# MLP0's first product as seven products of half blocks, with S5's preparation cut into pieces beside it

## The edit

With pairs of hidden blocks as a 2x2 of 128 columns by two halves of the width (512 each), and the tokens as a 2x2 of two halves of the width by 256 tokens, the first product is now done by seven products in place of eight. Each is four matmuls of 256 tokens. VectorE makes four sums of the pair's weights (128x512 each) two pairs ahead, four sums of the tokens (128x1024 each) once, and adds the products together out of PSUM with seven additions of 128x256. ScalarE copies one quarter out and does the positive part and the square, which VectorE did. Two sets of three banks alternate. S5's parameters, poles and powers, which VectorE did in three blocks, are spread over pairs 3 to 7 of the first half; its ends and from_state blocks are built further ahead of the place where TensorE uses them; the powers of two move behind the second half's pairs. Constants that are dead by then share one buffer with the sums. The core of the diff:

```diff
+    PAIRS = 8
+    ENDS_AT, LAGS_AT = (1, 4), (3, 6)
+    ENDS_BUILT_AT, FROM_BUILT_AT = (0, 3, 6), (1, 5)
+    S5_BLOCKS = ({0: 6, 1: 13, 2: 19, 3: 27}, {6: 3, 7: 11})
+
...
+    def mlp0_bank(s, t):
+
+        return ((2, 0, 1, 3), (4, 5, 2, 3))[s][t]
+
...
+    def tensor_mlp0_pairs(self, T, half):
+
+        first_pair = lambda p: (half, p) == (0, 0)
+
+        def product(bank, place, lhs, rhs, user):
+            out = self.ps[:, bank, place * N_LAT:(place + 1) * N_LAT]
+            for k in range(4):
+                ins = self.mm(T, out, lhs[:, k, :], rhs[:, k, :], k == 0, k == 3)
+            if user:
+                ins.then_inc(self.sem("psum_for_" + user), 1)
+
+        def free(bank):
+            T.engine.wait_ge(*T.freed(bank))
+
+        def tokens(p, j):
+            if first_pair(p):
+                T.engine.wait_ge(self.sem("token_sums"), T.due("token_sums"))
+            return self.mlp0_token_sum(j)
+
+        def weights(p, j, w):
+            T.engine.wait_ge(self.sem("down_sums"), T.due("down_sums"))
+            return self.mlp0_weight_sum(p, j, w)
+
+        def fourth(p, w):
+            a = 3 * (p % 2)
+            free(a)
+            product(a, 0, w[:, 4:8, P:2 * P], tokens(p, 3), "vector")
+            T.hand([a], "vector")
+
+        h, last = self.hT, None
+        for p in range(self.PAIRS):
+            a, b, c = (3 * (p % 2) + j for j in range(3))
+            slot = self.tile_opens(T) if p else self.tile_begins(T)
+            w = self.ring[:, slot, :].rearrange("p (k n) -> p k n", n=256)
+            free(a)
+            product(a, 0, w[:, 0:4, 0:P], h[:, 0:4, 0:N_LAT], None)
+            product(a, 1, w[:, 4:8, 0:P], h[:, 4:8, 0:N_LAT], "scalar")
+            T.hand([a], "vector")
+            if p:
+                fourth(p - 1, last)
+                T.first = True
+            free(b)
+            product(b, 0, weights(p, 0, w), tokens(p, 0), None)
+            product(b, 1, weights(p, 1, w), tokens(p, 1), "vector")
+            T.hand([b], "vector")
+            self.tensor_mlp0_beside(T, half, p, 0)
+            free(c)
+            product(c, 0, weights(p, 2, w), h[:, 4:8, N_LAT:TOK], None)
+            product(c, 1, weights(p, 3, w), tokens(p, 2), "vector")
+            T.hand([c], "vector")
+            self.tensor_mlp0_beside(T, half, p, 1)
+            last = w
+        fourth(p, last)
+
+    def tensor_mlp0_beside(self, T, half, p, late):
+
+        if half == 0:
+            if late and p < 2:
+                self.tensor_gate(T, 0, [(5, p)], [6, 7])
+            if late and p == 3:
+                self.tensor_s5_turn_a(T)
+            if late and p in (4, 5):
+                for n in (2 * p - 8, 2 * p - 7):
+                    self.tensor_s5_turn_c(T, n)
+            return
+        at = p if late else p - 1
+        if at in self.ENDS_AT:
+            for m in ((0, 1) if late else (2, 3)):
+                self.tensor_s5_ends(T, 4 + self.ENDS_AT.index(at), m)
+        if late and p in self.LAGS_AT:
+            self.tensor_s5_lags(T, 4 + self.LAGS_AT.index(p))
+
...
+    def vector_mlp0_token_sum(self, V, j):
+
+        first, second = self.hT[:, 0:4, 0:N_LAT], self.hT[:, 0:4, N_LAT:TOK]
+        third, fourth = self.hT[:, 4:8, 0:N_LAT], self.hT[:, 4:8, N_LAT:TOK]
+        sums = [self.mlp0_token_sum(i) for i in range(4)]
+        in0, in1 = ((second, first), (fourth, sums[0]), (fourth, second), (third, sums[1]))[j]
+        V.engine.tensor_tensor(sums[j], in0, in1, ALU.subtract).then_inc(self.sem("token_sums"), 1)
+        V.engine.wait_ge(self.sem("token_sums"), V.due("token_sums"))
+
+    def vector_mlp0_weight_sum(self, V, half, p, j):
+
+        tile = self.mlp0_tiles[half] + p
+        if j == 0:
+            V.engine.wait_ge(self.sem(f"slot{tile % SLOTS}_loaded"), 16 * (tile // SLOTS + 1))
+        w = self.ring[:, tile % SLOTS, :].rearrange("p (k n) -> p k n", n=256)
+        first, second = w[:, 0:4, 0:P], w[:, 0:4, P:2 * P]
+        third, fourth = w[:, 4:8, 0:P], w[:, 4:8, P:2 * P]
+        sums = [self.mlp0_weight_sum(p, i, w) for i in range(4)]
+        in0, in1 = ((second, fourth), (sums[0], first), (third, sums[1]), (first, second))[j]
+        V.engine.tensor_tensor(sums[j], in0, in1, ALU.subtract if j else ALU.add).then_inc(self.sem("down_sums"), 1)
+        V.engine.wait_ge(self.sem("down_sums"), V.due("down_sums"))
+
+    def vector_mlp0_pairs(self, V, half):
+
+        def add(out, bank, place, other, name="vector_step"):
+            V.engine.tensor_tensor(out, self.ps[:, bank, place * N_LAT:(place + 1) * N_LAT], other, ALU.add)                .then_inc(self.sem(name), 1)
+            V.engine.wait_ge(self.sem(name), V.due(name))
+
+        def quarters(p):
+            return [self.h1T[:, f, o:o + N_LAT] for f in (2 * p, 2 * p + 1) for o in (0, N_LAT)]
+
+        def lower_left(p):
+            left = quarters(p)[2]
+            V.engine.wait_ge(self.sem("psum_for_vector"), V.due("psum_for_vector"))
+            add(left, 3 * (p % 2), 0, left, "vector_released")
+            V.engine.sem_inc(self.sem("hidden_summed"), 1)
+
+        def weight_sums(p):
+            for j in range(4):
+                self.vector_mlp0_weight_sum(V, half, p, j)
+
+        def taken():
+            V.engine.wait_ge(self.sem("psum_for_vector"), V.due("psum_for_vector"))
+
+        for p in range(self.PAIRS):
+            a, b, c = (3 * (p % 2) + j for j in range(3))
+            upper_left, upper_right, left, right = quarters(p)
+            V.engine.wait_ge(self.sem("quarter_copied"), V.due("quarter_copied"))
+            add(upper_left, a, 1, right, "vector_released")
+            if p:
+                lower_left(p - 1)
+            taken()
+            add(upper_right, b, 1, right)
+            taken()
+            add(left, c, 1, upper_right)
+            add(upper_right, b, 0, upper_right)
+            add(right, b, 0, left, "vector_released")
+            add(upper_right, c, 0, upper_right, "vector_released")
+            V.engine.sem_inc(self.sem("hidden_summed"), 1)
+            if p + 2 < self.PAIRS - 1:
+                weight_sums(p + 2)
+            if p == self.PAIRS - 2:
+                weight_sums(p + 1)
+            self.vector_mlp0_beside(V, half, p)
+        lower_left(p)
+
+    def vector_mlp0_beside(self, V, half, p):
+
+        if half == 0:
+            if p == 0:
+                self.vector_norm_scales(V, 1, 0)
+            if p == 3:
+                self.vector_s5_turned_a(V)
+                self.vector_s5_angles(V)
+            if p in (4, 5):
+                for n in (2 * p - 8, 2 * p - 7):
+                    self.vector_s5_turned_c(V, n)
+            if p == 4:
+                self.vector_s5_poles(V)
+            if p == 5:
+                self.vector_s5_powers(V, range(2, 5))
+            if p == 6:
+                self.vector_s5_powers(V, range(5, CL + 1))
+            if p == 7:
+                self.vector_s5_scaled_b(V)
+                self.vector_s5_powers_for_ends(V)
+            return
+        if p in self.ENDS_BUILT_AT:
+            self.vector_s5_ends(V, 4 + self.ENDS_BUILT_AT.index(p))
+        if p in self.FROM_BUILT_AT:
+            self.vector_s5_from_state(V, 4 + self.FROM_BUILT_AT.index(p))
+
+    def scalar_mlp0_pairs(self, A, half):
+
+        def squared(f):
+            row = self.h1T[:, f, :]
+            A.engine.wait_ge(self.sem("hidden_summed"), A.due("hidden_summed"))
+            A.engine.activation(row, row, ACT.Relu).then_inc(self.sem("scalar_step"), 1)
+            A.engine.wait_ge(self.sem("scalar_step"), A.due("scalar_step"))
+            A.engine.activation(row, row, ACT.Square).then_inc(self.sem("hidden_tiles"), 1)
+            A.engine.wait_ge(self.sem("hidden_tiles"), A.due("hidden_tiles"))
+
+        for p in range(self.PAIRS):
+            A.engine.wait_ge(self.sem("psum_for_scalar"), A.due("psum_for_scalar"))
+            A.engine.copy(self.h1T[:, 2 * p + 1, N_LAT:TOK], self.ps[:, 3 * (p % 2), 0:N_LAT]).then_inc(self.sem("quarter_copied"), 1)
+            A.engine.wait_ge(self.sem("quarter_copied"), A.due("quarter_copied"))
+            if p:
+                squared(2 * p - 2)
+                squared(2 * p - 1)
+            if half == 0 and p < 2:
+                self.scalar_gate_rows(A, (p,), [6, 7, 6, 7])
+                if p:
+                    self.scalar_gates_done(A)
+            if half == 0 and p == 3:
+                self.scalar_s5_parameters(A)
+            if half and p - 1 in self.ENDS_AT:
+                self.scalar_s5_build_ends(A, 4 + self.ENDS_AT.index(p - 1), (2, 3))
+            if half and p in self.ENDS_AT:
+                self.scalar_s5_build_ends(A, 4 + self.ENDS_AT.index(p), (0, 1))
+            if half and p in self.LAGS_AT:
+                self.scalar_s5_build_lags(A, 4 + self.LAGS_AT.index(p))
+        squared(2 * p)
+        squared(2 * p + 1)
+
...
     def tensor_mlp0(self, T):
         h1 = self.h1T
         for half in range(2):
```

(200 more changed lines are left out.)

## What the kernel has to compute

```python
def squared_relu_mlp(h, w1, w2):                 # h 512 x 1024, w1 1024 x 4096, w2 4096 x 1024
    return jnp.square(jax.nn.relu(h @ w1)) @ w2
...
x = x + mod_l[:, 5] * squared_relu_mlp(h_l, mlp_w1[l], mlp_w2[l])
xc = xc + mod_c[5] * squared_relu_mlp(h_c, mlp_w1[l], mlp_w2[l])
```

```python
dt = jnp.exp(f(log_dt))[:, None]
a_bar = jnp.exp(dt * a)                          # poles; their powers 2..8 are needed too
b_bar = ((a_bar - 1) / a)[..., None] * lax.complex(f(b_re), f(b_im))
```

## Where the time went without the edit

| | before |
|---|---|
| time, median of 3 | 2465.02 us |
| profiled execution: its own time | 2466.3 us |
| profiled execution: span | 2464.3 us |
| TensorE busy | 2321.7 us (94%) |
| TensorE weight loads | 1515.9 us (62%) |
| VectorE busy | 1324.3 us (54%) |
| ScalarE busy | 423.3 us (17%) |
| GpSimd busy | 205.5 us (8%) |
| matmuls and transposes as recorded | 10818 |
| chain that ended last, TensorE / VectorE | 82% / 11% |

### Its profile

One profiled execution on the slowest core, in us unless ns is written; L12 is line 12 of the kernel. 1 busy time (PEld: TensorE's weight loads), 2 busy tenths in 40 slices (PEclk: granted clock), 3 DMA queues, 4 the chain that ended last, 5 costly groups with the idle time before them and its releaser, 6 DMA issues.

```text
span 2464.3 us, 27851 instructions
## 1 busy us (share of the span) xinstructions
PE 2321.7 (94%) x10818; PEld 1515.9 (62%) x10818; DVE 1324.3 (54%) x2569; ACT 423.3 (17%) x933; POOL 205.5 (8%) x396
## 2 busy tenths in 40 slices
PE   7999889999999976899999999889999999988998
PEld 3445554444444443468678866658867876656885
DVE  2136743286464039134548763358767775147775
ACT  2122532001011025210001101321101110132110
POOL 1000001205546020000001000000000000000000
PEclk9999999999999986999999999999999999999999
DMA  7546303324444239534556554325455554614543
GB/s 279 203 151 236 137 18 83 90 69 154 154 150 156 88 100 378 168 123 141 160 194 193 154 169 128 128 86 185 152 165 173 166 159 146 187 35 154 169 139 102
DMA packets 253506, 371.05 MB, mean 151 GB/s; under 512 B 24838, under 2 KB 182016, under 8 KB 248640
## 3 DMA queue, kind: packets, MB, share of 16 engines
q1 hardware_dynamic: 235856, 332.30, 41.6%
q0 software_dynamic: 16752, 36.44, 4.6%
q10 hardware_dynamic: 768, 0.53, 0.1%
HBM read 345.10 MB, written 22.02 MB: 149 GB/s over the span
## 4 chain that ended last, share of the span: by engine, by line
PE 82%; DVE 11%; issue 2%; ACT 2%; DMA 1%; POOL 1%; SPq 0%; DVEq 0%; ACTq 0%; POOLq 0%
PE banks L222 73%; DMA weights<-in_ada_w 1%; PE banks L2734 1%; PE banks L3346 1%; PE banks L1381 1%; PE banks L447 1%; DVE big L2822 1%; PE banks L2084 1%; POOL big L1828 1%; PE banks L3332 0%; PE banks L2497 0%; PE banks L1059 0%; PE banks L1415 0%; DVE normed_rows L1682 0%; DVE big L2809 0%
## 5 line engine op out<-in xcount | busy, mean ns | idle before, releaser
L222 PE MATMUL banks<-weights,big 128*128 128x256 f32 (+4 forms) x2128 | 576.9, 442 | 11.3 <-DVE big L1073 9.4
L222 PE MATMUL banks<-weights,h_columns 128*128 128x256 f32 (+4 forms) x1664 | 537.5, 478 | 13.7 <-issue 5.5
L222 PEld LDWEIGHTS banks<-weights,big 128*128 128x128 f32 (+2 forms) x2128 | 339.9, 185 | 207.6 <-issue 139.1
L222 PEld LDWEIGHTS banks<-weights,h_columns 128*128 128x128 f32 x1664 | 317.0, 193 | 212.5 <-issue 154.2
L222 PE MATMUL banks<-h_columns,weights 128*128 128x512 f32 (+1 forms) x1024 | 338.9, 491 | 4.2 <-ACTq L2522 2.4
L222 PEld LDWEIGHTS banks<-h_columns,weights 128*128 128x128 f32 x1024 | 195.6, 193 | 133.7 <-issue 115.0
L222 PE MATMUL banks<-big 128*128 128x256 f32 x1040 | 235.6, 383 | 15.2 <-DVE big L2809 8.2
L222 PEld LDWEIGHTS banks<-big 128*128 128x128 f32 x1040 | 199.5, 192 | 44.8 <-issue 8.9
L2856 DVE TENSOR_TENSOR big<-banks,big 128x256 f32<-128x256 f32 x308 | 130.2, 423 | 91.5 <-PE banks L222 85.9
L2150 POOL DMA_DIRECT2D s_inside<-kernel_lags x256 | 127.4, 506 | 42.9 <-ACT statistics L2134 40.6
L222 PE MATMUL banks<-normed_rows,big 128*128 128x384 f32 (+2 forms) x384 | 119.7, 447 | 2.8 <-issue 1.9
(11 more groups left out here) (482 smaller groups left out, 2255.1 us busy)
## 6 DMA issues: line engine op xcount, KB each, us to landing
weights<-in_mlp_w SPq DMA_DIRECT2D x52, 1024.0 KB, 5.4
weights<-in_ada_w SPq DMA_DIRECT2D x48, 1024.0 KB, 8.6
weights<-in_ffn_w_gate SPq DMA_DIRECT2D x44, 1024.0 KB, 5.4
weights<-in_ffn_w_up SPq DMA_DIRECT2D x44, 1024.0 KB, 5.5
weights<-in_ffn_w_down SPq DMA_DIRECT2D x48, 768.0 KB, 4.3
weights<-in_w_out SPq DMA_DIRECT2D x12, 1024.0 KB, 6.1
weights<-in_mlp_w SPq DMA_DIRECT2D x16, 768.0 KB, 4.4
weights<-in_w_in SPq DMA_DIRECT2D x16, 768.0 KB, 4.4
```

The lines of the kernel that those rows point to most:

```text
L222: ins = T.engine.matmul(out, lhsT, rhs, start=start, stop=stop)
```

## Timing with the edit

New time over old: 0.9882, so faster.

| | before | after |
|---|---|---|
| time, median | 2464.95 us (4 runs) | 2435.75 us (4 runs, 2432.93 to 2438.91) |
| ratio | | 0.9882, 95% interval 0.9865 to 0.9899 |
| profiled execution: its own time | 2466.3 us | 2438.91 us |
| profiled execution: span | 2464.3 us | 2437.1 us |

The change takes 29.2 us off, 1.2%, with an interval of 25 to 33 us. The forecast had 24 us coming off, and the time lies 1.75 us under the low end of its range. The profiled execution of after happens to be the longest of its four; its span is 27.2 us shorter.

The account below looks back on a forecast made before the run. The prediction took TensorE's work to bound MLP0, where the change acts. From 2465.0 us it took 26.6 us for fewer TensorE columns and added 2.6 us of waits, giving 2441 us, range 2437.5 to 2450 us.

Parts of the forecast that it names:

- TensorE's columns set the gain: In MLP0 TensorE is always busy; time falls only with its work: 13.75 to 12.09 us a pair, 26.6 us saved.
- New waits of 2 to 3 us: In MLP0, TensorE waits on S5's block at pair 0 of the second half and on bank 3: 2 to 3 us.
- The sum: Whole kernel: time before, less TensorE's saving, plus new waits: 2465.0 - 26.6 + 2.6 = 2441 us.
- The low end of 2437.5 us: Whole kernel: the fastest time in the forecast range of 2437.5 to 2450 us, around 2441 us.
- The way to a slower time, 2470 us: MLP0: VectorE falls behind every pair, TensorE waits some 2 us in each of 16, giving back 32 us; slower: 0.04.

## Looking back

### Why the prediction was right in its mechanism and wrong in its range

**TensorE's columns set the gain: right.** The forecast priced a pair of hidden blocks at 13.75 us by eight products and at 12.09 us by seven, 26.6 us over 16 pairs. The changed kernel's trace has two pairs in 24.19 us. With eight products put back (the squaring on VectorE again, S5's pieces as changed) the kernel took 2459.45 us against 2436.46 us, so the seven products are worth 23.0 us after their own waits. That is the main cause of the 29.2 us measured.

**New waits of 2 to 3 us: right in size, and in place for the larger part.** They are 2.5 us: 1.10 us for bank 3 at the start of the second product and 0.39 us for the S5 block built beside pair 0 of the second half, where the forecast put them, and two of 0.37 and 0.63 us for banks, which it did not name.

**The sum: the step that failed.** It read 2465.0 - 26.6 + 2.6, new waits on top of a kernel without any, because the forecast held that time comes off only as TensorE's work comes off. It had no term for waits that the move of S5's pieces takes away. But the kernel before had two inside MLP0: 1.26 us for a transfer that comes with S5's inputs, since the transposes that need it came earlier, and 1.73 us for the first S5 block, which takes VectorE some 7.5 us and was begun only 5.8 us before TensorE was ready for it. Moving the pieces took both away. With eight products and the pieces in the new places, MLP0 shows neither wait, and takes 482.91 us for 486.47. The forecast rested on two windows of MLP0 in which TensorE was busy all the time, 460 to 545 us and 568 to 783 us; the two waits, which end at 457.8 and 551.1 us, lie just outside them. With -3.0 the sum is 2438 us. MLP0 in the trace: -26.6 + 2.5 - 3.0 is -27.1 us, measured -26.1; of the 1.0 us left over, 0.8 us is that its last eight transposes took 1.97 us at a granted clock of 0.50, for 1.17 us at 0.99 before, and the rest isn't put down to anything.

**The low end of 2437.5 us: too close.** It left 3.5 us for everything under the likeliest case, and the missed waits are 3.0 of that. Single runs of one kernel differ by more: 2457.82 to 2468.44 us for the kernel before, 2428.91 to 2440.53 us for the changed one run again. Between two traces of the changed kernel, 6.0 us apart, MLP0 differs by 0.2 us and the last layer's mixer, which is untouched, by 3.5 us. So of the 5 us by which the forecast missed, 3.0 us are the old waits, and the last 2 us are no larger than this spread; the 1.4 us that the first trace shows behind MLP0 can't be told from it either. But the medians of the changed kernel's two sets of runs, 2435.75 and 2436.46 us, agree to 0.7 us and both lie under the mended sum of 2438 us; so a small gain outside MLP0 isn't ruled out, though no trace shows where it would be.

**The way to a slower time, 2470 us: it did not come, and the run nearest to it was slower still.** The forecast feared that VectorE falls behind in every pair and that TensorE waits some 2 us in each of 16. In the changed kernel these waits are 2.5 us in all. With seven products and S5's pieces in their old places the kernel took 2499.3 us, 35 us slower than before, though not by a wait in every pair. VectorE's work in a pair grew to some 6 us, which leaves 6 of 12.1 us, and the longer pieces became waits of TensorE: 13.8 us behind the parameters, 7.9 us behind the powers, 3.84 us before each of four ends blocks, 9.5 us before three from_state blocks, 46.7 us in all. And TensorE, having waited, worked on at a lower clock and took 20.0 us longer for the same matmuls. So the split and the earlier building do little by themselves (3.6 us of MLP0 with eight products), and turn the seven products from a loss of 35 us into a gain of 29. What was expected of that run, 2450 to 2462 us, missed the clock and the second half. There a block built in one pair and used in the next has only five of the seven products in between, 8.65 us at 1.73 us each. In the trace of one such block VectorE began on the pair's last four additions at 682.6 us, made the next weights' four sums and then the block, and was done at 694.9 us, 12.3 us later; TensorE had been ready since 691.1 us.

The Trainium skill, page "TensorE: Matmul & The Clock Gate", section "What's actually happening", says that a gate in front of the array passes a share of the 2.4 GHz pulses that depends on how busy it has been, and half of them when idle. The trace agrees: with S5's pieces in their old places, eight records of 256 columns took 3.62 us behind a wait of 3.84 us, at a granted clock of 0.50, and 1.89 us ahead of it, where the clock was 1.00.

### What to carry to other kernels

Fewer products pay by TensorE's columns only as long as the engine that makes the sums keeps ahead; so find the longest piece of other work on that engine between two deadlines, not its mean load, and cut it to the slack of a step. Before new waits are added to a sum, list the waits that the stretch already has: a move of work beside them may take them away. And a wait that TensorE takes on can cost more than its length, in the clock of what comes behind it.

### What the runs showed of the hardware

- Much of the difference between two runs of one kernel goes with the granted clock and lies in busy time, not in waits: the spans of the changed kernel's two traces are 6.0 us apart, and the same 11202 records kept TensorE busy 2297.5 us in one and 2292.2 us in the other, 5.3 us apart. In the last layer's mixer the same 1139 records took 256.86 us at 0.96 and 253.87 us at 0.97.
- Behind the waits of 3.84, 7.9 and 13.8 us, and behind two of 3.0 us, TensorE ran for a few us at a granted clock of 0.50, which is the level of 1.2 GHz, before it was back at 1.00, the level of 2.4 GHz: 8 records of 256 columns took 3.62 us behind a wait of 3.84 us, and 1.89 us at full clock. With 46.7 us of waits MLP0 lost a further 20.0 us to it.
- The same wait doesn't always cost the same. Behind MLP0's last wait, 2.42 us in each of four traces, the same eight transposes took 1.17 us at a granted clock of 0.99 (the kernel before), 1.50 us at 0.73 (eight products in the new places), and 1.97 us at 0.50 (both traces of the changed kernel).
